# A decoder step on one core: early centring of three norms, and stages that begin on half of the rows

## The chip, the cores and the metric

The kernel runs on one core of one Trainium2 chip. The time is the device time of one execution in microseconds (us), and the metric is the median over runs. VectorE, ScalarE, TensorE and GpSimd (POOL) have their own instruction queues and meet at semaphores; SP issues most of the DMAs.

## The reference, cut to what matters

One inference step of a trunk of two layers for 304 tokens (272 of a prompt with its meta tokens, 32 samples), width 1024. Layer 0 is retention and mLSTM, then a SwiGLU of width 2816; layer 1 is gated DeltaNet and GLA, then a mixture of eight experts. After each half layer stands a norm over the width:

```python
def _layer_norm(x, g, b):
    xf = x.astype(jnp.float32)
    mu = xf.mean(-1, keepdims=True)
    var = jnp.square(xf - mu).mean(-1, keepdims=True)
    return ((xf - mu) * lax.rsqrt(var + LN_EPS) * g.astype(jnp.float32) + b.astype(jnp.float32)).astype(x.dtype)
...
x = _layer_norm(ALPHA * x + h, p['ln0_mix_g'], p['ln0_mix_b'])
f = _swiglu(x, p['ffn0_w_gate'], p['ffn0_w_up'], p['ffn0_w_down'])
x = _layer_norm(ALPHA * x + f, p['ln0_ffn_g'], p['ln0_ffn_b'])
```

Three of the four norms are touched: `n0m_` (after the mixer of layer 0), `n0f_` (after its SwiGLU) and `n1m_` (after the mixer of layer 1).

## The kernel before, in words

**Layout.** Activations stand transposed: the width lies in 8 row blocks of 128 partitions, the 304 tokens along the free dimension. xT, zT and mix are such arrays of 128 x 8 x 304. A mean over the width is therefore a sum over partitions and blocks, and TensorE makes it: a float32 matmul of each block with meanD, a 128 x 128 constant of 1/1024, all 8 into one bank of PSUM, which then holds the mean on every partition.

**Precision.** Large products are made of three: every weight and activation is split into a rounded high part (ScalarE, `*_hi`) and the rest (VectorE, `*_lo`), and `mm3` multiplies hi by hi, hi by lo and lo by hi (L615 to L617). So a weight tile goes DMA, ScalarE, VectorE, TensorE, and its two or three buffers come free when TensorE has finished an earlier tile.

**A norm before.** VectorE adds each product block to the residual (`residual0` L2227 for n0m, `add` L2288 for n0f, `residual1` L2237 for n1m). `ln_sum` (L735 to L741) sums those blocks on TensorE, some between the last products, the rest behind them. Then VectorE subtracts the mean in four pieces of two blocks (L2244), ScalarE squares each (L1530), `ln_var` (L743 to L751) runs 3 matmuls that only keep TensorE busy (`warm`, L733), 8 sums of squares, and 6 more warm ones. ScalarE makes 1/sigma by LN and EXP (L1535, L1536). VectorE multiplies half by half (L2249), applies gain and bias (L2256), and where a split product follows, ScalarE makes the high part of the result (L1542) and VectorE the low part (`x_lo`, L1978). Between centring and 1/sigma VectorE does work for the next stage (`prepare`): low parts of the first two gate/up weights at n0m (`ffn_first`, L2264), of the first two projection weights at n0f (`first_lo`, L1988), of the first expert weight at n1m (`unit_lo(0)`, L2598). At n1m ScalarE's `unit_hi(0)` (L1735) stands ahead of LN.

**What stands before and behind.** n0m: the output projection runs in units 36 to 39 of two blocks each, the mLSTM state updates between them (L680 on TensorE, `m_update` L2105 and L2107 on VectorE, ahead of `residual0` in its queue). The SwiGLU follows: 2 halves of 11 hidden units j (two banks each, gate and up, 8 blocks of x) and 8 down products d. Unit j waits for the hidden rows of unit j - 2 and, in effect, for its weights, whose high part ScalarE makes when unit j - 2 is complete on TensorE. n0f: the 8 down products are the ones before; the low part of down weight d + 2 stands ahead of `add(d)` in VectorE's queue, and ScalarE makes its high part when product d is complete. Behind it stand `narrow(1)` (gates, L609) and the 28 projection units `unit1`, with a convolution on VectorE (L2358 to L2366). n1m: `residual1` has `proj_lo(3)` ahead of blocks 2 and 3; behind the norm stand the router (L1251), its small chain on VectorE, the gather of tokens and `xg_lo` (L2680), then the experts.

All of this order is written out by hand, engine by engine.

Of the kernel before, what the change touches and what calls it, by code (L numbers as in the profile page):

```python
# [85 lines left out]
def build(nc, I, O):  # L86
# [75 lines left out]
    with ctx:  # L162
# [277 lines left out]
        LNB = {"n0m_": 2, "n0f_": 0, "n1m_": 4}  # L440

# [149 lines left out]
        def _(pe):  # L591
# [10 lines left out]
            def narrow(layer):  # L602
# [3 lines left out]
                for k in range(KT):  # L606
# [3 lines left out]
                last.then_inc(s("small_pe"), 1)  # L610
# [37 lines left out]
            def unit1(n):  # L648
# [5 lines left out]
                for k in range(KT):  # L654
                    last = mm3(PS[:, 6 + n % 2, 0:T], [w[0][:, k, :], w[1][:, k, :]], [x[0][:, k, :], x[1][:, k, :]], k == 0, k == KT - 1)
                last.then_inc(s("q_pe"), 1)
# [78 lines left out]
            def ln_sum(p, ks, ready, count):  # L735

                for k in ks:
                    pe.wait_ge(*at(ready, count - KT + k + 1))
                    last = mm(PS[:, LNB[p], 0:T], meanD, zT[:, k, :], start=k == 0, stop=k == KT - 1)  # L739
                if KT - 1 in ks:  # L740
                    last.then_inc(s(p + "mean"), 1)  # L741

            def ln_var(p):  # L743
                bank = 7 if LNB[p] < 6 else 4
                warm(3, bank)
                for k in range(KT):
                    if k % 2 == 0:
                        pe.wait_ge(*at(p + "sq", k // 2 + 1))
                    last = mm(PS[:, LNB[p] + 1, 0:T], meanD, mix[:, k, :], start=k == 0, stop=k == KT - 1)
                last.then_inc(s(p + "var"), 1)  # L750
                warm(6, bank)  # L751

            def mean_between(p, count):

                return lambda t: ln_sum(p, {1: range(4), 3: range(4, 6)}.get(t, ()), "b_ev", count)

            def ffn():
# [4 lines left out]
                def half(e, is_last):  # L762
                    for j in range(FT):
                        pe.wait_ge(*at("f0_lo", e * UN + (UC + j + 1)))
                        pe.wait_ge(*at("f0_hid_ev", e * FT + max(j, 1)))
                        for gu in range(2):
                            for k in range(KT):
                                if (j, gu, k) == (0, 0, 4):
                                    pe.wait_ge(*at("xlo", 6))
# [2127 lines left out]
```

## Time and profile before

| | us |
|---|---|
| median of 3 runs (lowest, highest) | 1496.48 (1495.94, 1501.11) |
| the profiled execution, its own time | 1487.38 |
| its span, first to last instruction | 1485.6 |
| TensorE matmul busy | 1404.6 (95%) |
| VectorE busy | 996.4 (67%) |
| ScalarE busy | 723.0 (49%) |
| mean granted TensorE clock | 0.969 |

Positions in time below are us from the start of the span. The profile ends a matmul by a model and lets matmuls overlap, so a matmul of 304 columns shows as 0.30 and the next starts 0.14 later. A value in square brackets behind a row is the time the engine stood idle before it, and what released it. The granted clock is a share of full speed: 1.00 is 2.4 GHz, 0.50 is 1.2 GHz.

### The profile page before, as it was taken

The numbers are of one execution on the slowest core, as the hardware profiler recorded it, in microseconds if no ns is written. First come the engines' busy times: TensorE is split into PE (matmuls) and PEld (weight loads), VectorE is DVE, ScalarE is ACT, GpSimd is POOL, SyncE is SP. The second block draws the span as 40 slices with busy tenths as digits, with TensorE's granted clock in tenths as the row PEclk, the third lists the DMA queues.
The fourth block names the chain that finished last, engine by engine and source line by source line (L and its number), as shares of the span: only waits on it lengthen the run. The fifth ranks groups of instructions, "written<-read, shape, count | busy, mean of one in ns | idle before, by whom it ended". The sixth has DMA issues, their size and how long they took to land.

```text
span 1485.6 us, 18615 instructions
## 1 busy us (share of the span) xinstructions
PE 1404.6 (95%) x8014; PEld 1202.4 (81%) x8014; DVE 996.4 (67%) x948; ACT 723.0 (49%) x608; POOL 256.8 (17%) x166
## 2 busy tenths in 40 slices
PE   7999997999999989999998897999999999999994
PEld 6898886799999788997667566888888888888882
DVE  4533466654454578662866756878888888888886
ACT  3434312433333467311221434767777677677771
POOL 0110303000000001000421040000000004356771
PEclk9999998999999999999798987999999999999997
DMA  6532732646443133212245275999999993400003
GB/s 248 162 102 86 238 100 77 222 141 192 145 132 114 39 98 102 80 54 58 66 140 183 83 266 219 370 384 382 380 371 392 385 377 141 170 15 15 16 15 101
DMA packets 80890, 254.81 MB, mean 172 GB/s; under 512 B 11568, under 2 KB 47700, under 8 KB 68008
## 3 DMA queue, kind: packets, MB, share of 16 engines
q1 hardware_dynamic: 66008, 224.53, 41.7%
q0 software_dynamic: 14800, 29.10, 6.4%
q8 instruction: 63, 1.03, 0.3%
q14 instruction: 19, 0.16, 0.0%
HBM read 306.09 MB, written 16.70 MB: 217 GB/s over the span
## 4 chain that ended last, share of the span: by engine, by line
PE 77%; DVE 11%; DMA 5%; ACT 4%; issue 3%; POOL 0%; POOLq 0%; SPq 0%; DVEq 0%; ACTq 0%
PE PS L615 11%; PE PS L617 10%; PE PS L616 10%; PE PS L1321 7%; PE PS L1319 7%; PE PS L1324 7%; DMA u_raw<-in_w_moe 4%; PE PS L595 3%; PE PS L1342 3%; PE PS L1346 3%; PE PS L1343 3%; PE PS L1021 2%; ACT u_hi L1735 1%; PE PS L733 1%; PE PS L739 1%
## 5 line engine op out<-in xcount | busy, mean ns | idle before, releaser
L2598 DVE TENSOR_TENSOR u_lo<-u_raw,u_hi 128x2816 fp32r<-128x2816 f32 x144 | 442.9, 3090 | 106.8 <-ACT u_hi L1735 106.5
L1735 ACT ACTIVATE u_hi<-u_raw 128x2816 fp32r<-128x2816 f32 x144 | 368.1, 2562 | 163.9 <-DMA u_raw<-in_w_moe 113.6
L615 PE MATMUL PS<-x_in_hi,p_hi 128*128 128x304 f32 x480 | 155.5, 324 | 10.7 <-DVE x_in_lo L1978 10.7
L1319 PE MATMUL PS<-u_hi,xg_hi 128*128 128x512 f32 x576 | 141.6, 378 | 4.9 <-DVE xg_lo L2680 2.5
L617 PE MATMUL PS<-x_in_hi,p_lo 128*128 128x304 f32 x480 | 146.2, 305 | 0.0
L616 PE MATMUL PS<-x_in_lo,p_hi 128*128 128x304 f32 x480 | 146.2, 305 | 0.0
L1321 PE MATMUL PS<-u_hi,xg_lo 128*128 128x512 f32 x576 | 142.5, 380 | 0.0
L1924 POOL DMA_INDIRECT u_raw<-in_w_moe,wpick x48 | 125.4, 2612 | 90.5 <-PE PS L1324 66.4
L1324 PE MATMUL PS<-u_lo,xg_hi 128*128 128x512 f32 x576 | 140.9, 377 | 0.0
L615 PE MATMUL PS<-x_out_hi,w_parts 128*128 128x304 f32 x416 | 127.5, 306 | 7.0 <-DVE x_out_lo L1978 7.0
L617 PE MATMUL PS<-x_out_hi,w_parts 128*128 128x304 f32 x416 | 126.5, 304 | 0.0
L616 PE MATMUL PS<-x_out_lo,w_parts 128*128 128x304 f32 x416 | 125.9, 303 | 0.0
L1319 PEld LDWEIGHTS PS<-u_hi,xg_hi 128*128 128x128 f32 x576 | 102.8, 189 | 27.3 <-DVE xg_lo L2680 3.3
L1321 PEld LDWEIGHTS PS<-u_hi,xg_lo 128*128 128x128 f32 x576 | 103.1, 191 | 21.6
L1324 PEld LDWEIGHTS PS<-u_lo,xg_hi 128*128 128x128 f32 x576 | 102.3, 190 | 21.2
L1993 DVE TENSOR_TENSOR p_lo<-p_raw,p_hi 128x1024 fp32r<-128x1024 f32 x40 | 50.1, 1256 | 102.5 <-ACT p_hi L1415 102.5
L1342 PE MATMUL PS<-u_hi,ht_hi 128*128 128x512 f32 (+1 forms) x288 | 107.5, 377 | 1.2 <-issue 1.2
L1343 PE MATMUL PS<-u_hi,ht_lo 128*128 128x512 f32 (+1 forms) x288 | 106.4, 373 | 0.0
L615 PEld LDWEIGHTS PS<-x_in_hi,p_hi 128*128 128x128 f32 x480 | 91.9, 192 | 17.4 <-DVE x_in_lo L1978 10.7
L616 PEld LDWEIGHTS PS<-x_in_lo,p_hi 128*128 128x128 f32 x480 | 92.0, 192 | 0.4
L617 PEld LDWEIGHTS PS<-x_in_hi,p_lo 128*128 128x128 f32 x480 | 91.8, 191 | 0.0
L2264 DVE TENSOR_TENSOR w_parts<-wring,w_parts 128x2048 fp32r<-128x2048 f32 x20 | 45.8, 2292 | 66.4 <-ACT w_parts L1553 66.4
(536 smaller groups left out, 2496.7 us busy)
## 6 DMA issues: line engine op xcount, KB each, us to landing
u_raw<-in_w_moe SPq DMA_DIRECT2D x96, 1408.0 KB, 8.3
p_raw<-in_w_first SPq DMA_DIRECT2D x40, 512.0 KB, 3.5
p_raw<-in_w_second SPq DMA_DIRECT2D x28, 512.0 KB, 3.5
dring<-in_ffn_w_down SPq DMA_DIRECT2D x8, 1408.0 KB, 7.4
wring<-in_ffn_w_gate SPq DMA_DIRECT2D x9, 1024.0 KB, 5.6
wring<-in_ffn_w_up SPq DMA_DIRECT2D x9, 1024.0 KB, 8.7
wring<-in_w_out SPq DMA_DIRECT2D x2, 2048.0 KB, 7.9
o_rows<-zT POOLq DMA_DIRECT2D x6, 512.0 KB, 6.8
```

What stands on the lines that cost most here:

```text
L615: mm(out, w[0], x[0], start=start, stop=False)
L616: mm(out, w[0], x[1], start=False, stop=False)
L617: return mm(out, w[1], x[0], start=False, stop=stop)
L1319: mm(PSf[:, a:a + w], x_hi, w_hi[:, a:a + w], start=k == 0, stop=False)
L1321: mm(PSf[:, a:a + w], x_lo, w_hi[:, a:a + w], start=False, stop=False)
L1324: last = mm(PSf[:, a:a + w], x_hi, w_lo[:, a:a + w], start=False, stop=k == GUK - 1)
L1342: mm(o, h[0][:, j, :], w_hi[:, a:a + w], start=j == 0, stop=False)
L1343: mm(o, h[1][:, j, :], w_hi[:, a:a + w], start=False, stop=False)
L1735: A(uhi[n % HIS][:], uraw[n % RAW][:], COPY).then_inc(s("u_hi"), 1)
L1924: pool.indirect_dma_start(uraw[n % RAW][:], None, w_rows, bass.IndirectOffsetOnAxis(ap=wpick[:, o, u:u + 1], axis=0), bounds_check=NE * UP ...
L1993: TT(plo[n % PRAW][:], praw[n % PRAW][:], phi[n % PHI][:].bitcast(F32), SUB).then_inc(s("a_lo"), 1)
L2598: TT(ulo[n % RAW][:], uraw[n % RAW][:], uhi[n % HIS][:].bitcast(F32), SUB).then_inc(s("u_lo"), 1)
```

## The change

**Early centring.** When blocks 0 to 3 are in zT, VectorE adds them in pairs (`ln_shift`), TensorE makes half the mean of these four blocks from the two sums (`ln_mean`), and VectorE subtracts twice that from blocks 0 to 3, and from blocks 4 to 7 of what the residual will still be added to (xT, or zT at n0f). Blocks 0 to 3 now have mean zero, so the remaining mean, delta, is the sum of blocks 4 to 7 alone (`ln_delta`). **Squares** are taken of the values without delta, and the variance is their mean less delta squared. Squares of blocks 0 to 5 are added on VectorE to two (`ln_squares`), so `ln_var` has four matmuls. The squares of n0f stand in the arena, since mix is still in use by a weight. **Order:** `ln_mean` waits behind product 4 (counted from 0) of the eight in all three norms.

**Next stages.** The low part of x follows each half at once. At n0m TensorE runs units j = 0 and j = 1 on row blocks 0 to 3 and then on 4 to 7; at n0f likewise the narrow product and units 0 and 1. One weight's low part stands ahead of the multiply (`first`), the second between the halves (`after`). At n1m neither `unit_hi(0)` nor `unit_lo(0)` stands in the norm; they follow it.

```diff
-            def ln_sum(p, ks, ready, count):
+            def ln_mean(p):
+
+                pe.wait_ge(*at(p + "pairs", 1))
+                for k in range(2):
+                    last = mm(PS[:, LNB[p], 0:T], meanD, SQ[p][:, 6 + k, :], start=k == 0, stop=k == 1)
+                last.then_inc(s(p + "mean"), 1)
+
+            def ln_delta(p, ks):
 
                 for k in ks:
-                    pe.wait_ge(*at(ready, count - KT + k + 1))
-                    last = mm(PS[:, LNB[p], 0:T], meanD, zT[:, k, :], start=k == 0, stop=k == KT - 1)
+                    if k == 4:
+                        pe.wait_ge(*at(p + "cent", 1))
+                    pe.wait_ge(*summed(p, k))
+                    last = mm(PS[:, LNB[p], 0:T], meanD, zT[:, k, :], start=k == 4, stop=k == KT - 1)
                 if KT - 1 in ks:
-                    last.then_inc(s(p + "mean"), 1)
-
-            def ln_var(p):
-                bank = 7 if LNB[p] < 6 else 4
-                warm(3, bank)
-                for k in range(KT):
-                    if k % 2 == 0:
-                        pe.wait_ge(*at(p + "sq", k // 2 + 1))
-                    last = mm(PS[:, LNB[p] + 1, 0:T], meanD, mix[:, k, :], start=k == 0, stop=k == KT - 1)
-                last.then_inc(s(p + "var"), 1)
-                warm(6, bank)
-
-            def mean_between(p, count):
-
-                return lambda t: ln_sum(p, {1: range(4), 3: range(4, 6)}.get(t, ()), "b_ev", count)
+                    last.then_inc(s(p + "delta"), 1)
+
+            def ln_var(p, fill):
+                pe.wait_ge(*at(p + "sq", 3))
+                mm(PS[:, LNB[p] + 1, 0:T], meanD, SQ[p][:, 6, :], start=True, stop=False)
+                pe.wait_ge(*at(p + "sum", 1))
+                for k in range(2):
+                    mm(PS[:, LNB[p] + 1, 0:T], meanD, SQ[p][:, k, :], start=False, stop=False)
+                pe.wait_ge(*at(p + "sq", 4))
+                mm(PS[:, LNB[p] + 1, 0:T], meanD, SQ[p][:, 7, :], start=False, stop=True).then_inc(s(p + "var"), 1)
+                warm(fill, 7 if LNB[p] < 6 else 4)
...
+                    if e == 0:
+                        for a in range(2):
+                            pe.wait_ge(*at("xlo", 5 + a))
+                            for j in range(2):
+                                pe.wait_ge(*at("f0_lo", UC + j + 1))
+                                for gu in range(2):
+                                    for k in range(4 * a, 4 * a + 4):
+                                        w = [gu_parts(j, part)[:, gu, k, :] for part in range(2)]
+                                        last = mm3(PS[:, 2 * j + gu, 0:T], w, [x[0][:, k, :], x[1][:, k, :]], k == 0, k == KT - 1)
+                                if a:
+                                    last.then_inc(s("f0_hid_pe"), 1)
+                    for j in range(0 if e else 2, FT):
...
-                        if is_last and d >= 2:
-                            ln_sum("n0f_", [d - 2], "f0_down_ev", 4 + FE * KT)
+                        if is_last and d == 4:
+                            ln_mean("n0f_")
+                        if is_last and d >= 6:
+                            ln_delta("n0f_", [[4], [5, 6]][d - 6])
...
+            BETWEEN = {38: lambda k: ln_mean("n0m_") if k == 3 else None,
+                       39: lambda k: ln_delta("n0m_", {6: [4, 5], 7: [6]}[k]) if k in (6, 7) else None}
             for n in range(36, 40):
-                out_unit(n, lambda d: OBANK[d], lambda d: OFREE[d])
+                out_unit(n, lambda d: OBANK[d], lambda d: OFREE[d], BETWEEN.get(n))
                 if n == 36:
                     m_state(2, [at("m_stu", 1)])
                 if n == 37:
                     m_state(3, [at("m_stu", 2)])
-                if n == 38:
-                    ln_sum("n0m_", range(2), "a_ev", 40)
-            ln_sum("n0m_", range(2, KT), "a_ev", 40)
-            ln_var("n0m_")
-            pe.wait_ge(*at("xlo", 5))
+            ln_delta("n0m_", [7])
+            ln_var("n0m_", 10)
             ffn()
 
 
-            narrow(1)
-            pe.wait_ge(*at("xlo", 8))
+            for a in range(2):
+                ks = range(4 * a, 4 * a + 4)
+                narrow(1, ks)
+                pe.wait_ge(*at("xlo", 7 + a))
+                unit1(0, ks)
+                unit1(1, ks)
...
+            def sums_between(t):
+                if t == 0:
+                    ln_mean("n1m_")
+                if t >= 2:
+                    ln_delta("n1m_", [[4, 5], [6]][t - 2])
...
+            def layer_norm(p, scaled, where=None, gain=None):
+                act.wait_ge(*at(p + "cent", 1))
+                A(SQ[p][:, 0:4, :], zT[:, 0:4, :], SQR).then_inc(s(p + "sq"), 1)
+                act.wait_ge(*summed(p, 5))
+                A(SQ[p][:, 4:6, :], zT[:, 4:6, :], SQR).then_inc(s(p + "sq"), 1)
+                for k in (6, 7):
+                    act.wait_ge(*summed(p, k))
+                    A(SQ[p][:, k, :], zT[:, k, :], SQR).then_inc(s(p + "sq"), 1)
                 if p == "n0f_":
                     tables()
-                squared()
-                act.wait_ge(*at(p + "var", 1))
-                link(A(mix[:, 1, :], PS[:, LNB[p] + 1, 0:T], LN, bias=LN_EPS))
-                A(mix[:, 0, :], mix[:, 1, :], EXP, scale=-0.5).then_inc(s(p + "rstd"), 1)
+                act.wait_ge(*at(p + "spread", 1))
+                link(A(SQ[p][:, 1, :], SQ[p][:, 3, :], LN, bias=LN_EPS))
+                A(SQ[p][:, 0, :], SQ[p][:, 1, :], EXP, scale=-0.5).then_inc(s(p + "rstd"), 1)
...
-            layer_norm("n1m_", False, squared=lambda: unit_hi(0))
+            layer_norm("n1m_", False)
+            unit_hi(0)
...
                 for d, b in enumerate([2, 3, 6, 4, 7, 0, 1, 5]):
+                    if d == 4:
+                        ln_shift("n0m_", xT, 1.0)
+                    if d == 7:
+                        ln_squares("n0m_", 0)
                     dve.wait_ge(*at("a_pe", 41 + d))
                     TT(zT[:, d, :], xT[:, d, :], PS[:, b, 0:T], ADD).then_inc(s("a_ev"), 1)
+                ln_squares("n0m_", 1)
...
+            def ln_shift(p, tail, unit):
+
+                dve.wait_ge(*summed(p, 3))
+                TT(SQ[p][:, 6:8, :], zT[:, 0:2, :], zT[:, 2:4, :], ADD).then_inc(s(p + "pairs"), 1)
                 dve.wait_ge(*at(p + "mean", 1))
-                for c in range(4):
-                    z = zT[:, 2 * c:2 * c + 2, :]
-                    TT(z, z, PS[:, LNB[p]:LNB[p] + 1, 0:T].to_broadcast([128, 2, T]), SUB).then_inc(s(p + "cent"), 1)
-                prepare()
+                shift = PS[:, LNB[p]:LNB[p] + 1, 0:T].to_broadcast([128, 4, T])
+                STT(tail[:, 4:8, :], shift, -2.0 / unit, tail[:, 4:8, :], MUL, ADD)
+                STT(zT[:, 0:4, :], shift, -2.0, zT[:, 0:4, :], MUL, ADD).then_inc(s(p + "cent"), 1)
+                dve.wait_ge(*at(p + "cent", 1))
+
+            def ln_squares(p, c):
+
+                dve.wait_ge(*at(p + "sq", c + 1))
+                add = TT(SQ[p][:, 0:2, :], SQ[p][:, 0:2, :], SQ[p][:, 2 + 2 * c:4 + 2 * c, :], ADD)
+                if c == 0:
+                    link(add)
+                else:
+                    add.then_inc(s(p + "sum"), 1)
+
+            def layer_norm(p, gain, after=lambda: None, first=lambda: None, where=None, n=0):
+
+                delta = PS[:, LNB[p]:LNB[p] + 1, 0:T]
+                dve.wait_ge(*at(p + "delta", 1))
+                CP(SQ[p][:, 2:3, :], delta)
+                link(TT(zT[:, 0:4, :], zT[:, 0:4, :], delta.to_broadcast([128, 4, T]), SUB))
+                link(TT(SQ[p][:, 2:3, :], SQ[p][:, 2:3, :], SQ[p][:, 2:3, :], MUL))
+                dve.wait_ge(*at(p + "var", 1))
+                TT(SQ[p][:, 3:4, :], PS[:, LNB[p] + 1:LNB[p] + 2, 0:T], SQ[p][:, 2:3, :], SUB).then_inc(s(p + "spread"), 1)
+                link(TT(zT[:, 4:8, :], zT[:, 4:8, :], delta.to_broadcast([128, 4, T]), SUB))
+                first()
                 dve.wait_ge(*at(p + "rstd", 1))
                 for c in range(2):
                     z = zT[:, 4 * c:4 * c + 4, :]
-                    TT(z, z, mix[:, 0:1, :].to_broadcast([128, 4, T]), MUL).then_inc(s(p + "zn"), 1)
-                    if c == 1 and where:
-                        dve.wait_ge(*at(p + "x", 1))
-                        x_lo(where, 0, xT, n)
+                    TT(z, z, SQ[p][:, 0:1, :].to_broadcast([128, 4, T]), MUL).then_inc(s(p + "zn"), 1)
                     dve.wait_ge(*at(p + "zn", c + 1))
                     for k in range(4 * c, 4 * c + 4):
                         g = VEC[gain + "_g"] + k
                         last = TSC(xT[:, k, :], zT[:, k, :], vec[:, g:g + 1], vec[:, g + 8:g + 9], MUL, ADD)
                     last.then_inc(s(p + "x"), 1)
-                if where:
-                    dve.wait_ge(*at(p + "x", 2))
-                    x_lo(where, 1, xT, n + 1)
+                    if where:
+                        dve.wait_ge(*at(p + "x", c + 1))
+                        x_lo(where, c, xT, n + c)
+                        if c == 0:
+                            after()
...
+                    if e == FE - 1 and d == 4:
+                        ln_shift("n0f_", zT, 1.0)
+                    if e == FE - 1 and d == 7:
+                        ln_squares("n0f_", 0)
+                        ln_squares("n0f_", 1)
...
+            layer_norm("n0m_", "mix0", ffn_second, ffn_first, "out", 5)
...
+            layer_norm("n0f_", "ffn0", lambda: unit1_lo(1), lambda: unit1_lo(0), "in1", 7)
...
-            for n in range(2, HIS):
+            for n in range(1, HIS):
                 unit_lo(n)
```

## Rows read from the trace of the kernel before

**Rows 1.** The page, part 4: the chain that ended last, by engine.
```profile
PE 77%; DVE 11%; DMA 5%; ACT 4%; issue 3%; POOL 0%; POOLq 0%; SPq 0%; DVEq 0%; ACTq 0%
```
**Rows 2.** Chain of waits around n0m: start, us, engine, what, line, count.
```profile
259.63 3.07 PE PS L739 x12
...
265.28 4.11 PE PS L749 x16
...
270.36 1.44 DVE zT L2249
...
277.39 1.44 DVE x_out_lo L1978
```
**Rows 3.** The same chain around n0f.
```profile
500.92 1.53 PE PS L739 x6
...
510.10 1.44 DVE zT L2249
```
**Rows 4.** The same chain around n1m.
```profile
820.18 2.06 PE PS L739 x8
...
828.36 3.09 DVE u_lo L2598
831.45 1.35 DVE zT L2249
...
837.20 2.21 PE PS L1251 x8
```
**Rows 5.** One line, VectorE's centring: durations in ns (lowest/median/highest), starts, shapes.
```profile
L2244 DVE TENSOR_TENSOR zT<-zT,PS x12: 777/779/789, 262.7 to 824.4; 128x608 f32<-128x608 f32 x12
```
**Rows 6.** Timeline, VectorE at n0m: start, duration, engine, line, operation, [idle before].
```profile
253.19 2.58 DVE L2227 TENSOR_TENSOR zT<-xT,PS 128x304 f32<-128x304 f32 x6
```
**Rows 7.** Timeline, TensorE at n0m.
```profile
253.33 0.41 PE L615 MATMUL PS<-x_out_hi,p_hi 128*128 128x304 f32 x1 [0.78 <-DVE stB L2107]
...
276.41 0.38 PE L615 MATMUL PS<-x_out_hi,w_parts 128*128 128x304 f32 x1 [1.89 <-DVE x_out_lo L1978]
```
**Rows 8.** Timeline at n0f, ScalarE (two rows) and VectorE (one row).
```profile
485.63 1.38 ACT L1575 ACTIVATE d_parts<-dring 128x1408 fp32r<-128x1408 f32 x1 [3.74 <-PE PS L617]
490.76 1.38 ACT L1575 ACTIVATE w_parts<-dring 128x1408 fp32r<-128x1408 f32 x1 [3.74 <-PE PS L617]
...
487.05 1.63 DVE L2297 TENSOR_TENSOR d_parts<-dring,d_parts 128x1408 fp32r<-128x1408 f32 x1 [3.12 <-ACT d_parts L1575]
```
**Rows 9.** Timeline, VectorE's residual blocks 2 to 4, then 5, at n1m.
```profile
809.03 1.23 DVE L2237 SCALAR_TENSOR_TENSOR zT<-xT,PS 128x304 f32<-128x304 f32 x3
811.49 0.47 DVE L2237 SCALAR_TENSOR_TENSOR zT<-xT,PS 128x304 f32<-128x304 f32 x1 [1.24 <-PE PS L617]
```
**Rows 10.** Timeline behind n0m, ScalarE (units 2 and 3), then VectorE (unit 2).
```profile
284.23 1.91 ACT L1553 ACTIVATE w_parts<-wring 128x2048 fp32r<-128x2048 f32 x1 [3.31 <-PE PS L617]
...
290.91 1.91 ACT L1553 ACTIVATE w_parts<-wring 128x2048 fp32r<-128x2048 f32 x1 [4.45 <-PE PS L617]
...
286.28 2.29 DVE L2264 TENSOR_TENSOR w_parts<-wring,w_parts 128x2048 fp32r<-128x2048 f32 x1 [7.46 <-ACT w_parts L1553]
...
289.37 0.47 DVE L2284 TENSOR_TENSOR hid_lo<-mix,hid_hi 128x304 fp32r<-128x304 f32 x1
```
**Rows 11.** Timeline, VectorE's first convolution behind n0f.
```profile
523.33 0.18 DVE L2358 COPY arena<-cst 128x24 f32<-128x24 f32 x1 [1.74 <-ACT arena L1672]
```
**Rows 12.** Timeline, VectorE's low part of the first tokens.
```profile
862.80 1.22 DVE L2680 TENSOR_TENSOR xg_lo<-PS,xg_hi 128x1024 fp32r<-128x1024 f32 x1 [1.52 <-ACT xg_hi L1739]
```
**Rows 13.** Waits between 500 and 560: who waited for whom, total, times, longest.
```profile
PE PS L595 <- DVE stB L2351: 4.2, 1, 4.2
```
**Rows 14.** Windows, TensorE alone: window, length, PE busy (matmuls), granted clock, DMA share, GB/s.
```profile
530.00:531.00 1.00, 1.00 (x10) 1.00 0.64 66
538.00:539.00 1.00, 1.00 (x5) 0.50 0.00 0
```
**Rows 15.** Windows, all: PE, PEld, DVE, ACT, POOL busy, granted clock, DMA share, GB/s.
```profile
232.00:240.00 8.00, 5.31 (x21) 5.31 (x22) 6.67 (x11) 1.18 (x1) 1.09 (x2) 0.50 0.14 40
```

More of the change, by code:

```diff
@@ L599, in row, with narrow @@
                 return ident[0:n, h:h + 1].to_broadcast([n, 128])
-            def narrow(layer):
+            def narrow(layer, ks=range(KT)):
                 pe.wait_ge(*at(("ld_wsm", "ld_l1")[layer], (16, 64)[layer]))
                 n = (36, 80)[layer]
-                for k in range(KT):
+                for k in ks:
                     if layer == 1 and k % 4 == 0:
@@ L609, in narrow @@
                     last = mm(PS[0:n, NARROW[layer], 0:T], wsm[layer][:, k, :], xT[:, k, :], start=k == 0, stop=k == KT - 1)
-                last.then_inc(s("small_pe"), 1)
+                if KT - 1 in ks:
+                    last.then_inc(s("small_pe"), 1)
             def mm3(out, w, x, start, stop):
@@ L646, in unit0, with unit1 @@
                         between(k)
-            def unit1(n):
+            def unit1(n, ks=range(KT)):
                 w, x = (phi[n % PHI], plo[n % PRAW]), xsplit["in1"]
@@ L653, in unit1 @@
                     pe.wait_ge(*q_evicted(n - 2))
-                for k in range(KT):
+                for k in ks:
                     last = mm3(PS[:, 6 + n % 2, 0:T], [w[0][:, k, :], w[1][:, k, :]], [x[0][:, k, :], x[1][:, k, :]], k == 0, k == KT - 1)
-                last.then_inc(s("q_pe"), 1)
+                if KT - 1 in ks:
+                    last.then_inc(s("q_pe"), 1)
             def out_unit(n, bank, free, between=None):
@@ L1022, in solve @@
                     last.then_inc(s("sv_pe"), 1)
-            for n in range(NU1):
+            for n in range(2, NU1):
                 unit1(n)
@@ L1241, in _ @@
             group(0, xsplit["out"], lambda t: [at("l_stu", 2)])
-            group(1, xsplit["out"], lambda t: [at("l_stu", 4)], between=mean_between("n1m_", 4 * GEND))
-            ln_sum("n1m_", [6, 7], "b_ev", 4 * GEND)
-            ln_var("n1m_")
+            def sums_between(t):
[3 more added lines that the diff above has]
+                    ln_delta("n1m_", [[4, 5], [6]][t - 2])
+            group(1, xsplit["out"], lambda t: [at("l_stu", 4)], between=sums_between)
+            ln_delta("n1m_", [7])
+            ln_var("n1m_", 7)
             pe.wait_ge(*at("ld_router", 32))
@@ L2271, in ffn_first, with ffn_second @@
                 hidden_lo(p, 0, 0)
-                hidden_lo(p, 0, 1)
+            def ffn_second():
+                hidden_lo("f0_", 0, 1)
             def ffn():
@@ L2309, in _ @@
             residual0()
-            layer_norm("n0m_", "mix0", ffn_first, "out", 5)
+            layer_norm("n0m_", "mix0", ffn_second, ffn_first, "out", 5)
             dve.wait_ge(*at("n0m_z", 1))
```

30 lines of the change are left out of this document (13 added, 17 removed), and 7 rows, old and new, of the table SHARED.

## The prediction

> **What bounds the kernel now.** I read the page's chain first: TensorE carries 77% of it and VectorE 11% [rows 1]. So a norm over the width costs what TensorE spends between its last product before the norm and its first product after it. I then read that chain in time around each of the three norms.
>
> n0m [rows 2]: the products end at 259.63; six sums of 0.51 us (3.07), three warm matmuls, eight sums of squares (4.11), and VectorE's first multiply by 1/sigma starts at 270.36. The second half of x_lo ends at 278.8. n0f [rows 3]: the products end at 500.92 and the multiply starts at 510.10; VectorE's first convolution, on the path behind it, starts at 523.33 [rows 11]. n1m [rows 4]: the products end at 820.18, the multiply starts at 831.45 (with a u_lo of 3.09 on the path), the router product resumes at 837.20. Those are stretches of 19.2, 22.4 and 17.0 us; the change works inside them and on what lies right before and behind.
>
> **Prices used.** One block sum on TensorE: 4.11/8 = 0.51 us. VectorE over 1216 columns: 1.43 [rows 2]. The same over 608: 0.78 [rows 5]. One residual block: 2.58/6 = 0.43 when several follow one another [rows 6], 0.47 alone. A scalar_tensor_tensor over 1216 columns with PSUM as one operand has no row; the 304-column one takes 0.47 [rows 9], so four of them bound it at 1.9 from above, and the 1216-column tensor_tensor at 1.43 from below. I take 1.45, since columns, not the instruction, set the other rows.
>
> **Step 1, the early mean.** It is no free insertion. TensorE is told to wait for "pairs" right behind product 4 of the products 0 to 7, VectorE makes pairs only after residual block 3, and product 5 and everything behind it on TensorE's queue waits.
>
> n0m: VectorE starts the residual at 253.19 [rows 6], block 3 is out at 254.95, pairs at 255.75, the two mean matmuls end at 256.85. TensorE started product 5 at 253.33 [rows 7]. Two sums stand before the last product's end in both versions, so its end moves by +3.5.
>
> n0f: VectorE's queue is worse placed. Ahead of residual block 4, and so of the pairs, stands the low part of down weight 6, whose high part ScalarE may make only when product 4 has ended. ScalarE starts it at 485.63; it takes 1.38 and VectorE's part 1.63 [rows 8]. The removed sums 0 and 1 put that start at 484.6, so TensorE idles 1.4 + 1.6 + 0.8, about 4.0 us, where it had no gap (products follow every 5.13 with one sum between [rows 8]). End of the last product: +4.0 + 1.02 (mean) + 0.51 (block 4) - 5 x 0.51 (old sums) = +2.9.
>
> n1m: residual blocks 2 and 3 can only start at 809.03, behind the low part of the fourth weight, while block 5 leaves at 811.49, right behind its product, and a product of 24 matmuls at 0.139 takes 3.34, so product 4 ended at 808.1 [rows 9]. Pairs are there at 810.7: TensorE idles 2.6. +2.6 + 1.02 + 1.02 - 4 x 0.51 = +2.6.
>
> **Step 2, the shorter tail.** After the last product there are now one or three block sums, four sums of squares, of which one waits for nothing, and on VectorE a copy, the head's shift (1.43), the square of delta, the variance, then the tail's shift (1.43), linked, before the multiply. The two additions of squares lie before the last product's end, except the second at n0m, which lies beside a sum.
>
> The sums of squares fall from eight to four; the ten or seven warm matmuls behind them (0.86 each: 2.58 for the three between 262.70 and 265.28 [rows 2]) end before the first product can start, except at n1m, where they hold the first router half by 0.9 us but not the second. No DMA is added, removed or moved past another. ScalarE's squares go beside the last products.
>
> n0m: products end 263.1, delta 264.2, then copy 0.47, shift 1.43, square 0.45, spread 0.46, tail 1.43, and one w_lo of 2.29 [rows 10] that used to lie, twice, under the sums of squares. Multiply at 270.7 against 270.36: the old cover is gone and VectorE's own queue is the bound. Nothing is gained up to here.
>
> n0f: delta 1.6 after the last product, variance 3.9, LN and EXP end at 5.35, but tail and the p_lo for unit 0 (1.2) last to 6.95. Multiply at +6.95 instead of +9.2.
>
> n1m: delta +1.1, spread +3.9, multiply +5.3, block 7 ready +11.1 = 833.9 against 837.15, since u_hi 0 and u_lo 0 left the path. Gain 3.2.
>
> **Step 3, starting on four blocks.** At n0m the first x_lo comes 5.0 after the multiply, at 275.6, and TensorE runs 48 products of it until 282.4 (0.139: the 48 of a unit take 290.91 - 284.23 = 6.68 [rows 10]). The other x_lo now stands behind w_lo 1 and ends at 283.1. Unit 0 is complete at 286.4 instead of 283.9, unit 1 at 289.8. But unit 2 needs weights and the hidden rows of unit 0, which begin when unit 0 is complete: ScalarE 284.23 to the last VectorE piece at 289.84 is 5.6 us [rows 10], 5.75 with the start. After: 292.2. Unit 2 used to start at 290.6. This stage loses 1.7 us; what is gained on half rows goes into a stall one unit later.
>
> At n0f units 0 and 1 start early, but the chain behind the norm then runs on VectorE (convolution, gates), whose first convolution waited until 523.33, 22.4 after the last product [rows 11]. Now x_lo ends at +18.4, p_lo 2 and the gate rows last to +21.5. Gain 0.9 against a start 2.9 later: +2.0.
>
> At n1m the u_lo that left the norm reappears: three, not two, stand before the first tokens' low part, where VectorE had 1.52 to spare [rows 12]. 3.05 - 1.52 = +1.5 on the first expert product. With the 3.2: -1.7.
>
> **Sum.** +1.7 + 2.0 - 1.7 = +2.0 us at full clock.
>
> **The clock.** Before, TensorE idled 4.2 us in front of L595 [rows 13]; before it 10 matmuls stand in 1 us at granted clock 1.00, behind it 5 at 0.50, which is 1.2 GHz instead of 2.4 [rows 14]. A dozen of them and some transposes ran so before the clock rose: 13 x (0.25 - 0.139) is about 1.5 us. n0f's new gap (4.0) is nearest to that row, n0m's (252.4 to 255.8, 3.4) is near; n1m's 2.6 is nearer to the gap of 1.89 us at 276.4, behind which a product still takes 0.38 and no more [rows 7]. I take two: +3.0; the bounds are none and three of the dear price below. Total **+5.0 us**.
>
> The Trainium skill, "TensorE: Matmul & The Clock Gate", Part 1 (the HAM clock gate), says that how many matmuls run at the low level differs between runs of the same kernel. One trace can't show that. By it the sum is no fixed +5.0 but moves between +2.0 and +6.5 from run to run.
>
> Against the profiled execution (1487.38) that is 1492.4. The three runs shown have a median 9.1 higher, with no stage to put that to, so I add the difference to the median: 1496.48 + 5.0 = 1501.5.
>
> **Rivals.**
>
> *The stalls are not there* (pairs ready when TensorE asks, or the wait falls under something I missed). For it: at n0m VectorE was late only through the state update; against: the order of queues is fixed in the code. n0m: multiply at 267.3, unit 2 at 288.9, -1.7. n0f -0.9. n1m -3.2 - 2.6 + 1.5 = -4.3. No clock loss. Total -6.9: 1489.6. It doesn't reach 0.5%. Chance 0.14.
>
> *The clock falls at each inserted wait and stays low longer* (slower). Place: behind ln_mean in the three norms. Price: between 232 and 240 the trace has 21 matmuls, all at granted clock 0.50 [rows 15]: 21 x 0.11 = 2.3 us. Three times 1.5 to 2.3 is 4.5 to 6.9, total +6.5 to +8.9: 1503.0 to 1505.4, taken as 1504.5. It decides once an idle stretch of 2.6 us (n1m) is enough to lower the clock. Chance 0.26. The same page of the Trainium skill, section on HAM oscillation, tells of a kernel whose every wait between tiles brought the low clock back; that is this rival.
>
> *The change does not shorten the tail at n1m* since VectorE's new small steps on delta, each linked to the one before, eat the 3.2: total +8.2, 1504.7. For it: five steps stand there now where four were. Against: what leaves the path, u_lo alone, is 3.09 [rows 4]. Chance 0.10.
>
> The forecast has 0.50.
>
> **The numbers.** About 0.5% (7.5 us) is what a measurement of this kernel can tell from no change. Forecast and first rival lie inside; the second lies a little more than half above +7.5, the third half, and repeated runs, which spread by 5 us, carry a tenth of the forecast over it: 0.14 + 0.05 + 0.05 = 0.24 slower. Faster 0.07 (half of the first rival, with noise), same 0.69. The range goes from -5, a first rival with some of the stalls, to +10.5, the dear end of the second and that noise: 1491.5 to 1507.
>
> **What would show it.** In the changed profile: TensorE idle before the pair sums of 3.4, 4.0 and 2.6 us, released by VectorE's pairs; granted clock 0.50 right behind the first two; multiply of n0m still near 270.7 (later by what the clock takes); an idle of 2.4 us before unit 2 of the feed-forward; u_lo x3 before xg_lo, with no idle ahead of xg_lo. Wrong if TensorE runs through the pair sums, or if unit 2 starts right behind unit 1.

## The result, and the profile after

| | before | changed |
|---|---|---|
| median of the comparison (7 runs each) | 1496.21 | 1504.79 |
| lowest and highest | 1488.16, 1501.11 | 1503.37, 1507.94 |
| ratio of changed to before, 95% interval | | 1.0067 (1.0042 to 1.0091) |
| profiled execution, and its span | 1487.38, 1485.6 | 1503.51, 1501.7 |
| mean granted clock | 0.969 | 0.963 |

The change costs 8.6 us by the medians and 16.1 us by the spans of the two traces. The difference between these two numbers is a finding of its own, below. The page of the changed kernel, parts 1 and 4, beside [rows 1]:

```profile
PE 1399.3 (93%) x7972; PEld 1199.8 (80%) x7972; DVE 1016.1 (68%) x966; ACT 722.9 (48%) x608; POOL 248.4 (17%) x166
...
PE 74%; DVE 12%; DMA 5%; ACT 4%; issue 4%; POOL 0%; POOLq 0%; SPq 0%; DVEq 0%; ACTq 0%
```

TensorE is busy 5.3 us less and the span is 16.1 us longer, so time went into waits. TensorE's waits over the whole changed kernel (who waited for whom: total, times, longest), those that are new or longer:

```profile
PE PS L1354 <- issue: 6.1, 1, 6.1
PE PS L749 <- DVE mix L2291: 5.8, 2, 3.1
...
PE PS L749 <- DVE arena L2291: 3.9, 1, 3.9
PE PS L758 <- DVE zT L2286: 2.8, 1, 2.8
...
PE PS L624 <- DVE hid_lo L2357: 2.5, 1, 2.5
```

L749 is ln_mean, and L2291 VectorE's pair sum: the three idles in front of the early mean are 3.1 (n0m), 3.9 (n0f) and 2.6 us (n1m, the rest of 5.8). L758 is ln_delta at n1m, L1354 the first expert product (2.4 before), L624 unit 2 of the feed-forward. Between these rows stands one more that is longer, L603 waiting for stA at 748 us (4.4, before 1.2). It is no loss: TensorE's work behind it is as late against before (10.5 us) as the work ahead of it, so some matmul records are missing there.

**n0m, chain of waits of the changed kernel**, to be read beside [rows 2] and [rows 10]:

```profile
254.94 0.80 DVE mix L2291
255.79 1.29 PE PS L749 x4
...
263.73 0.79 PE PS L758 x2
...
269.03 2.29 DVE w_parts L2335
271.33 1.35 DVE zT L2321
...
282.39 1.44 DVE x_out_lo L2017
283.87 0.41 PE PS L624
...
287.56 1.92 ACT w_parts L1591
289.61 2.29 DVE w_parts L2335
```

The multiply is at 271.3 (before 270.4), the second x_lo ends at 283.8 (278.8), and the chain leaves TensorE at 287.5 for ScalarE and VectorE, which it never did in this stage before: unit 2 waits for the hidden rows of unit 0.

**n0f, timeline of TensorE**, then of ScalarE and VectorE, beside [rows 3, 8]. The value in brackets is the idle before:

```profile
491.20 2.39 PE L749 MATMUL PS<-arena,cc 128*128 128x304 f32 x4 [3.89 <-DVE arena L2291]
492.95 0.90 PE L624 MATMUL PS<-hid_hi,w_parts 128*128 128x304 f32 x1
...
487.41 1.38 ACT L1613 ACTIVATE d_parts<-dring 128x1408 fp32r<-128x1408 f32 x1 [3.25 <-PE PS L626]
...
488.81 1.63 DVE L2375 TENSOR_TENSOR d_parts<-dring,d_parts 128x1408 fp32r<-128x1408 f32 x1 [2.62 <-ACT d_parts L1613]
490.36 0.78 DVE L2291 TENSOR_TENSOR arena<-zT 128x608 f32<-128x608 f32 x1
```

The path of the forecast: high part, low part, pair sum, 3.89 us of TensorE idle. Windows of TensorE around it (window, length, busy, granted clock):

```profile
486.00:491.00 5.00, 1.31 (x10) 0.89 0.52 204
491.00:496.00 5.00, 4.80 (x15) 0.50 0.00 0
496.00:501.00 5.00, 5.00 (x35) 0.93 0.00 0
```

**n1m, timeline of the changed kernel**: ScalarE's squares, VectorE's sum of squares and last residual block, TensorE's sum of that block:

```profile
835.08 1.22 ACT L1564 ACTIVATE mix<-zT 128x1216 f32<-128x1216 f32 x1 [17.86 <-PE PS L626]
...
836.33 1.62 DVE L2301 TENSOR_TENSOR mix<-mix 128x608 f32<-128x608 f32 x2 [5.13 <-ACT mix L1564]
837.87 0.47 DVE L2286 SCALAR_TENSOR_TENSOR zT<-xT,PS 128x304 f32<-128x304 f32 x1
...
838.38 1.38 PE L758 MATMUL PS<-zT,cc 128*128 128x304 f32 x2 [2.83 <-DVE zT L2286]
```

ScalarE starts its first square 8.7 us after VectorE had the centred blocks (826.4), and only when the last product is done. The last product ends at about 834.8 and VectorE starts its residual block at 837.87, 3.0 us later. Nothing in the prediction says this.

**Where the 16.1 us lie.** Starts of the same instructions in both traces, as differences between neighbours. The landmarks are: the last state update before n0m, the low part of gate/up weight 4, the last residual block of n0f, the first convolution, the last low part ahead of n1m, the last residual block of n1m, the router logits' copy, the first expert product, the end. The third column is a second trace of the kernel before (run r_before).

| stretch | before | before, again | changed | changed - before |
|---|---|---|---|---|
| n0m and the first units | 48.8 | 49.6 | 51.4 | +2.6 |
| to the last block of n0f | 201.4 | 201.4 | 207.2 | +5.8 |
| n0f to the first convolution | 22.4 | 22.4 | 21.3 | -1.1 |
| layer 1 up to the low part | 283.5 | 291.6 | 286.5 | +3.0 |
| to the last block of n1m | 13.4 | 13.4 | 20.6 | +7.2 |
| n1m to the logits | 20.0 | 20.1 | 15.8 | -4.3 |
| to the first expert product | 23.9 | 22.4 | 26.2 | +2.4 |
| experts and end | 621.4 | 619.3 | 621.8 | +0.4 |

What lies before the first landmark differs from trace to trace by up to 5.4 us, with no edit there, so single traces are compared below by their stretches and not by their spans. In layer 1 the first convolution is 7.4 us late, and so are the first transposes behind it (544.46 against 537.02): the +3.0 of that row falls wholly behind the transposes.

### The profile page after: what moved, and what is told of

It is laid out like the page before. It is cut to its first block, busy times and chain, and to the rows that moved or that the text cites. A ratio compares the mean times of both kernels' runs of the same rounds, so it can differ in the third digit from the quotient of the medians.

```text
span 1501.7 us, 18565 instructions
## 1 busy us (share of the span) xinstructions
PE 1399.3 (93%) x7972; PEld 1199.8 (80%) x7972; DVE 1016.1 (68%) x966; ACT 722.9 (48%) x608; POOL 248.4 (17%) x166
## 4 chain that ended last, share of the span: by engine, by line
PE 74%; DVE 12%; DMA 5%; ACT 4%; issue 4%; POOL 0%; POOLq 0%; SPq 0%; DVEq 0%; ACTq 0%
PE PS L624 10%; PE PS L626 9%; PE PS L625 9%; PE PS L1354 7%; PE PS L1356 7%; PE PS L1359 7%; DMA u_raw<-in_w_moe 4%; PE PS L1377 3%; PE PS L1378 3%; PE PS L1381 3%; PE PS L603 3%; PE PS L1050 2%; ACT u_hi L1773 1%; PE PS L743 1%; DVE mix L2762 1%
## 5 line engine op out<-in xcount | busy, mean ns | idle before, releaser
L624 PE MATMUL PS<-x_in_hi,p_hi 128*128 128x304 f32 x480 | 156.7, 326 | 10.5 <-DVE x_in_lo L2017 10.5
L1354 PE MATMUL PS<-u_hi,xg_hi 128*128 128x512 f32 x576 | 142.3, 380 | 8.6 <-issue 6.1
L624 PE MATMUL PS<-x_out_hi,w_parts 128*128 128x304 f32 x416 | 128.2, 308 | 8.8 <-DVE x_out_lo L2017 6.3
L1963 POOL DMA_INDIRECT u_raw<-in_w_moe,wpick x48 | 120.2, 2503 | 93.6 <-PE PS L1359 62.6
L1354 PEld LDWEIGHTS PS<-u_hi,xg_hi 128*128 128x128 f32 x576 | 103.6, 191 | 30.8 <-issue 6.3
L1359 PEld LDWEIGHTS PS<-u_lo,xg_hi 128*128 128x128 f32 x576 | 102.4, 190 | 21.3
L624 PEld LDWEIGHTS PS<-x_in_hi,p_hi 128*128 128x128 f32 x480 | 92.9, 194 | 18.3 <-DVE x_in_lo L2017 11.5
```

What stands on the lines that cost most here:

```text
L624: mm(out, w[0], x[0], start=start, stop=False)
L1354: mm(PSf[:, a:a + w], x_hi, w_hi[:, a:a + w], start=k == 0, stop=False)
L1359: last = mm(PSf[:, a:a + w], x_hi, w_lo[:, a:a + w], start=False, stop=k == GUK - 1)
L1963: pool.indirect_dma_start(uraw[n % RAW][:], None, w_rows, bass.IndirectOffsetOnAxis(ap=wpick[:, o, u:u + 1], axis=0), bounds_check=NE * UP ...
```

## The experiments

All ratios are to the kernel before, in runs on the same chip. The changed kernel was timed only in the comparison above, so what an edit gains over it is taken here from two ratios; the 95% interval of such a difference is about 5 us to either side. Theory A was mine after the result: the cost sits at the three norms as the table has it.

**1. The kernel before again.** No edit.

> The kernel before, once more, for a second trace. Theory A (the extra time of the change sits at the three norms): the stretches at the norms are those of its first trace, 259.6 to 278.8, 500.9 to 523.3 and 820.2 to 837.2 (19.2, 22.4, 17.0 us, each within 0.5), and whatever sets its median 9 us above the first profiled execution lies elsewhere, in the granted clock. Rival B: the norms themselves vary by some us from execution to execution. Time 1492 to 1500, ratio 1.000.

Measured: 1495.4 us, ratio 1.001 (0.9987 to 1.0033). The three norms' stretches are the same to 0.1 us, but for the one at n0m (+0.8), where the granted clock fell once, for a few us, behind an idle of 1.89 us. Layer 1 takes 8.1 us longer. It begins with the idle of [rows 13]; windows of TensorE of the first trace, then of the second:

```profile
545.00:555.00 10.00, 10.00 (x60) 1.00 0.23 82
...
575.00:585.00 10.00, 9.81 (x75) 1.00 0.34 105
```

```profile
545.00:555.00 10.00, 10.00 (x37) 0.66 0.16 59
...
575.00:585.00 10.00, 10.00 (x49) 0.59 0.01 2
```

Same code, same start of the stage within 0.3 us: in one execution 60 and 75 matmuls in 10 us, in the other 37 and 49. My forecast was laid on a trace whose layer 1 was 8 us luckier.

**2 to 4. One norm undone at a time.** Each restores at one norm the code before, its first units of the next stage included.

```diff
-            layer_norm("n0m_", "mix0", ffn_second, ffn_first, "out", 5)
+            layer_norm_before("n0m_", "mix0", lambda: (ffn_first(), ffn_second()), "out", 5)
...
-            layer_norm("n0f_", "ffn0", lambda: unit1_lo(1), lambda: unit1_lo(0), "in1", 7)
+            layer_norm_before("n0f_", "ffn0", lambda: (unit1_lo(0), unit1_lo(1)), "in1", 7)
...
-            layer_norm("n1m_", "mix1")
-            unit_lo(0)
+            layer_norm_before("n1m_", "mix1", lambda: unit_lo(0))
+            unit_lo(1)
```

(and so on TensorE and ScalarE; layer_norm_before is the function of the kernel before).

> The changed kernel with n0m and the first feed-forward units as before. Theory A: unit 2 of the feed-forward starts 2.6 us earlier, as the two traces showed, and no more; time 1502.2 (-2.6). Rival B (n0m sets off a lower clock further on, or gains that hide a cost): it moves by less than 1 us or by more than 4.

> The changed kernel with n0f and the start of layer 1 as before. Theory A: the idle of 3.9 us in front of the pair sums and the lower clock behind it go, and the first convolution starts 4.8 us earlier; with the lower clock behind the gate rows up to 7.8. Time 1497 to 1500. Rival B: the idle alone counts and the clock doesn't, -2.0 us, 1502.8.

> The changed kernel with n1m as before. Theory A: it costs 5.7 us in the changed trace (offset from 10.4 us before it to 16.1 at the end), so -5.7, 1499.1. Rival B (my forecast of this norm): it gains 1.7 at full clock and loses at most 1.5 by the clock, so nothing to +2, 1505 to 1507.

| run | median | ratio, interval | what its trace shows |
|---|---|---|---|
| u_n0m | 1500.12 | 1.0057 (1.0032 to 1.0081) | n0m stretch 48.8 (changed 51.4); the rest as changed, to n0f 206.2 |
| u_n0f | 1504.40 | 1.0062 (1.0036 to 1.0089) | to n0f 201.5, n0f 22.4, but layer 1 291.6 (and n0m 53.0, to the first expert product 27.8) |
| u_n1m | 1498.60 | 1.0041 (1.0017 to 1.0064) | 13.4, 20.1, 23.9 as before |

The traces give back what theory A said at n0m (48.8 for 51.4) and n1m (57.3 for 62.6 over its three stretches). The times tell less. Against the changed kernel's 1.0067 the three ratios are lower by 1.5, 0.7 and 3.9 us (n0m, n0f, n1m), each within the 5 us of the interval, so no single norm is shown by its time alone. Undoing n0f is the odd case: its 5.8 us come back in the trace, and 5.1 of them are lost again in layer 1, which falls to the low-clock pattern of the second trace of before. Neither theory foresaw that. The cost of n0f is in the norm; whether it shows in the total hangs on the clock in layer 1. From the first transposes there to the low part ahead of n1m, the traces with the changed n0f and no fill take 272.8 to 273.0 us in five cases, 275.9 in one (run 8) and 277.5 in one (moved, run 10); the three with the old n0f take 269.8, 277.9 and 277.9. So neither form of n0f is tied to one pattern.

**5. Fill the idle in the kernel before.**

```diff
                 if n == 3:
+                    warm(4, 4)
                     pe.wait_ge(*at("g_rows", 1))
```

> The kernel before with four warm matmuls (3.4 us) in front of the wait for the gate rows at 533 us. Theory A: what spreads the kernel before by 13 us from run to run is the granted clock behind that 4.2 us idle; its two traces need 269.8 and 277.9 us from the first transposes there to the last w_lo at 807 us. With the idle filled this stretch is near 270 in each run, and the median falls by 3 to 7 us. Rival B: the spread has another source, the fill is off the path, no change beyond 0.2%.

Measured: 1487.85 us, ratio 0.9953 (0.9925 to 0.9981). From the first transposes to the low part ahead of n1m it needs 268.3 us, where the two traces of the kernel before need 269.8 and 277.9. Windows of TensorE:

```profile
535.00:545.00 10.00, 9.19 (x51) 1.00 0.24 77
545.00:555.00 10.00, 10.00 (x60) 1.00 0.24 82
```

Four matmuls that compute nothing make the kernel before 0.5% faster. That the low clock behind this idle is a loss is shown. The runs still spread over 14.6 us (1481.42 to 1496.02), so it is not the only source of the spread: that part of theory A fell. One trace can't say whether the stretch is near 270 in each run.

**6. The early mean one product later**, at all three norms.

```diff
-            BETWEEN = {38: lambda k: ln_mean("n0m_") if k == 3 else None,
+            BETWEEN = {38: lambda k: ln_mean("n0m_") if k == 7 else None,
...
-                        if is_last and d == 4:
+                        if is_last and d == 5:
...
-                if t == 0:
+                if t == 1:
                     ln_mean("n1m_")
```

> The changed kernel with ln_mean one product later in all three norms (behind product 5). Nothing else changes. Theory A: the idles in front of the pair sums (3.1, 3.9 and 2.6 us) and the lower clock behind two of them go; part of the cost comes back as later residual blocks. n0m multiply 1.5 us earlier, n0f last product 5 us earlier, n1m last product 4 us earlier: 10 us in these stretches, and 1494 to 1500 in all, since the later stretch moves with the clock. Rival B: the waits only move, to the products behind (VectorE's 2.9 us of shifts stand before block 4), gain under 3 us.

Measured: 1491.05 us, ratio 0.9986 (0.996 to 1.0012): by the ratios 12 us faster than the changed kernel, and not to be told from the kernel before. That is more than the 10 us expected, and the median lies below the range of theory A. TensorE's waits in it:

```profile
PE PS L758 <- DVE zT L2286: 2.8, 1, 2.8
...
PE PS L758 <- DVE zT L2270: 0.5, 1, 0.5
PE PS L749 <- DVE mix L2291: 0.4, 1, 0.4
```

Of 9.6 us of idle in front of L749, 0.4 are left. To the last block of n0f it needs 200.4 us (207.2 changed, 201.4 before), to the last block of n1m 16.5 (20.6, 13.4). The granted clock does not fall at n0f. Rival B (the waits only move on) is out: 0.5 us reappears, at n0m. The 2.8 us in front of L758 are ScalarE's wait at n1m (run 7), as before the edit. The early place of the mean is the largest single cause of the loss.

**7. ScalarE's wait at n1m, and the order of the low parts.**

```diff
-            act.wait_ge(*at("b_pe", 4 * GEND))
             layer_norm("n1m_", False)
+            act.wait_ge(*at("b_pe", 4 * GEND))
             unit_hi(0)
...
-            for n in range(1, HIS):
+            for n in range(1, HIS - 1):
                 unit_lo(n)
             tokens_lo(0)
+            unit_lo(HIS - 1)
```

The wait protects the arena, into which unit_hi writes; the squares of n1m go to mix and don't need it.

> The changed kernel, n1m alone edited: ScalarE's wait for all eight products stands behind the norm (ahead of u_hi) and not before it, and u_lo 3 stands behind the first tokens' low part. Theory A: ScalarE squared nothing before the last product, which held VectorE's last residual block and delta by 3 us; that and 1.6 us of the late xg_lo go. Stretch from the last w_lo to the router logits 3 us shorter, from there to the first expert product 1.5 shorter; -4.5 in all, 1500. Rival B: the squares are hidden and tokens' gather bounds, less than 1 us.

Measured: 1498.06 us, ratio 1.0028 (1.0006 to 1.005), by the ratios 5.8 us faster than the changed kernel. Timeline, ScalarE's first square and VectorE's last block and last steps, beside the fence of n1m above:

```profile
826.19 1.22 ACT L1564 ACTIVATE mix<-zT 128x1216 f32<-128x1216 f32 x1 [9.19 <-DVE zT L2295]
...
830.90 1.61 DVE L2301 TENSOR_TENSOR mix<-mix 128x608 f32<-128x608 f32 x2
834.87 0.47 DVE L2286 SCALAR_TENSOR_TENSOR zT<-xT,PS 128x304 f32<-128x304 f32 x1 [2.35 <-PE PS L626]
...
865.78 6.08 DVE L2672 TENSOR_TENSOR u_lo<-u_raw,u_hi 128x2816 fp32r<-128x2816 f32 x2
871.78 1.22 DVE L2754 TENSOR_TENSOR xg_lo<-PS,xg_hi 128x1024 fp32r<-128x1024 f32 x1
```

Counted from the low part ahead of n1m, the squares stand 8.7 us earlier, and the last block leaves with its product. The two stretches of n1m together: 32.3 us, against 36.4 changed and 33.4 before. Of the 4.1 us gained, 2.8 lie up to the last block and 1.3 behind it, where the changed kernel's granted clock falls a second time (0.66 over 838 to 843, behind the 2.83 us idle in front of L758) and this one's doesn't. To the first expert product it takes 23.8 instead of 26.2. Theory A was right in both (-4.1 and -2.4 for -3 and -1.5). The run holds two edits; they are told apart by place, the wait in the stretches of n1m, the order of the low parts in the stretch behind.

**8. Unit 0 alone by halves.**

```diff
-                            for j in range(2):
+                            for j in range(1):
...
-            layer_norm("n0m_", "mix0", ffn_second, ffn_first, "out", 5)
+            layer_norm("n0m_", "mix0", lambda: None, ffn_first, "out", 5)
+            ffn_second()
```

(ScalarE's SILU of unit 0 also waits for the second low part, with whose source it shares memory.)

> The changed kernel with only unit 0 of the feed-forward split by halves of the rows; unit 1 runs whole behind it and its w_lo behind the second x_lo. Theory A: unit 0 is complete 2.2 us earlier, at 285.0, its hidden rows too, and unit 2 starts at 291.7 instead of 293.3: -1.6 us. Rival B: TensorE just idles before x_lo as before the change and unit 2 starts no earlier than 293.

Measured: 1506.11 us, ratio 1.0073 (1.0044 to 1.0103): no gain in the time. In the trace, from the multiply at n0m to the low part of weight 4 it takes 29.4 us, against 31.0 changed and 29.2 before: the 1.6 us are there. Layer 1 from the first transposes took 275.9 us in this trace instead of 272.8, by the granted clock (0.83 instead of 0.91 over the first 60 us), which is more than the gain. A loss of 1.6 us is shown by the trace alone, not by the time.

**9. The fill in the changed kernel**, `warm(6, 4)` at the place of run 5.

> The changed kernel with six warm matmuls in front of the wait for the gate rows, where it idles 6.3 us. Theory A (the granted clock sets the stretch from there to the last w_lo): 272.8 us becomes 268.3, as in the kernel before with its fill; median 4.5 us down, 1500. Rival B: the changed kernel's stretch has its 272.8 from waits, not from the clock; it stays above 272.

Measured: 1504.01 us, ratio 1.0065 (1.0043 to 1.0086). The stretch takes 269.5 us instead of 272.8, and the mean granted clock over its first 60 us is 0.97 instead of 0.91, so the clock made the difference there; but the ratio hardly moved (1.0067 to 1.0065). The 268.3 of theory A is not quite reached, since the clock still falls once. Neither expectation holds in the total; the trace backs theory A for the stretch. That trace is of the fastest of the eight executions.

**10 and 11. The four moves together, and with the fill.** `moved` is runs 6, 7 and 8 in one kernel, `best` adds the six warm matmuls.

> The changed kernel with four places moved: ln_mean one product later, unit 0 alone by halves, ScalarE's wait behind n1m, u_lo 3 behind the first tokens. Theory A: the stretches add: n0m as before the change, n0f 2 us shorter than before, n1m 3 to 4 shorter; 1487 to 1491, ratio 0.995. Rival B: the parts overlap and nothing is left beyond the late mean alone, 0.998 to 0.999.

> The kernel moved with six warm matmuls in front of the wait for the gate rows. Theory A: both gains add, ratio 0.990 to 0.992 (1480 to 1484), faster than the kernel before with its fill (0.995). Rival B: the clock drops elsewhere instead and it ends near the fill alone, 0.995.

Measured: moved 1483.28 us, ratio 0.9916 (0.9893 to 0.9939); best 1479.64 us, ratio 0.9891 (0.9865 to 0.9916). Both ratios are below those of every single edit, and moved is faster than theory A had it (1487 to 1491): n1m is 5.3 us shorter than before where 3 to 4 were expected. That came although its trace has the low clock in layer 1 (277.5 us). The intervals of moved and best overlap, so what the fill adds to moved is likely (3.6 us between the medians of six runs each) but not shown. Timeline of best at n1m, VectorE, where one run of residual blocks follows the shifts without a gap:

```profile
812.94 1.43 DVE L2297 SCALAR_TENSOR_TENSOR xT<-PS,xT 128x1216 f32<-128x1216 f32 x1 [1.82 <-PE PS L749]
814.28 1.41 DVE L2298 SCALAR_TENSOR_TENSOR zT<-PS,zT 128x1216 f32<-128x1216 f32 x1
815.73 1.23 DVE L2289 SCALAR_TENSOR_TENSOR zT<-xT,PS 128x304 f32<-128x304 f32 x3
816.98 1.62 DVE L2304 TENSOR_TENSOR mix<-mix 128x608 f32<-128x608 f32 x2
820.97 0.47 DVE L2289 SCALAR_TENSOR_TENSOR zT<-xT,PS 128x304 f32<-128x304 f32 x1 [2.37 <-PE PS L626]
```

Stretches of best against before: n0m 48.9 (48.8), to n0f 200.5 (201.4), n0f 21.3 (22.4), n1m together 28.2 (33.4), to the first expert product 22.3 (23.9).

## Why the prediction was right, point by point

**In total.** 1501.5 was forecast and 1504.8 measured, inside 1491.5 to 1507; the move by the medians is +8.6 where +5.0 stood. It lies beyond the half per cent, on the side that had 0.24. So the size was under-called, and the agreement is in part luck. Trace against trace the change costs 16.1 us where +5.0 stood, three times as much. The range held because the trace that I worked from was a fast one: of 97 timed executions of the kernel before five are faster, and the second trace is 8.1 us slower in layer 1. The median of the kernel before lies 8.8 us above its trace, that of the changed kernel only 1.3 above its own. The 9.1 us that I added "with no stage to put that to" have that stage, in the second trace.

**Step 1, the early mean: right.** Idles of 3.4, 4.0 and 2.6 were forecast, 3.1, 3.9 and 2.6 measured, each released by the pair sum. The price of the shift, which had no row, was 1.42 to 1.43 us for 1216 columns; I took 1.45. Run 6 shows the mechanism by taking it away: TensorE's wait goes from 9.6 to 0.4 us.

**Step 2 at n0m and n0f: right.** Multiply at n0m 271.2 against 270.7. n0f's gain behind the last block is 1.1 against 0.9.

**Step 2 at n1m: wrong.** The step that failed is "ScalarE's squares go beside the last products". At n1m ScalarE's queue has a wait for all eight products ahead of its part of the norm. Before, it cost nothing, as the centring came later anyway; the change lets the squares depend on less, and the old wait becomes the bound. The two stretches of n1m were to be 3.2 us shorter, with the 2.6 later of step 1 already counted (block 7 ready at 833.9 instead of 837.15), and came out 2.9 longer, a miss of 6.1 us. Of these, 3.0 are the last residual block behind ScalarE's squares, and 1.7 and 1.3 are the two falls of the clock there, priced at nothing. Run 7 moves the wait and gains 4.1, the second fall of the clock included; what remains against the forecast, 2.0, is about the first. I had listed the code ahead of the pair sums on VectorE's queue, and not what stands ahead of the squares on ScalarE's.

**Step 3 at n0m: right in kind, small in size.** +1.7 forecast, +2.6 measured. The wait of unit 2 was forecast at 2.4 and is 2.5 us; the rest came along the chain: the multiply 0.5 late, the second x_lo 0.7, the end of unit 0 0.9. Run 8 takes the split of unit 1 away and gets 1.6 back in the trace.

**Step 3 behind n1m: right.** +1.5 forecast for the third u_lo; run 7 gets 2.4 us back with the order changed, clock included.

**The clock: the term was mis-sized and misplaced.** I priced two drops at 1.5, behind n0m and n0f. In the changed trace there is none at n0m, one at n0f that costs 2.8 (5.8 less 2.97 of the step), and two at n1m: about 1.7 behind the early mean (its last product is 4.3 late where 2.6 is the step's) and 1.3 behind the idle in front of L758. I had taken an idle of 2.6 for harmless, since behind the 1.89 at 276.4 no product was slow; that was one trace. Behind the same 1.89 us the clock fell in the second trace of before and in that of run 5 (19 matmuls at 0.57 over 276 to 280, and 22 at 0.66 over 277 to 282). Then comes what I left out: the stage behind n0f, where the idle in front of the gate rows grows from 4.2 to 6.3 us:

```profile
PE PS L603 <- DVE stB L2425: 6.3, 1, 6.3
```

TensorE has more done when it gets there and VectorE is the bound, so the gain of starting early is turned into a longer idle. The longer idle itself costs nothing (the transposes stand 13.7 us behind the first convolution in both traces). What costs is the clock behind it: over the 60 us from the transposes on, the mean granted clock is 0.91, against 0.97 in the first trace of before, and the stage is 3.0 us longer. In the second trace of before it is 0.81, and against that one the stage is 5.1 us shorter. The rival of the clock (a fall at each inserted wait, 1504.5) met the time. It met the places in part: n0f and n1m in every trace with these waits, n0m in three of six, and the fall behind the gate rows it did not have.

The rival of the absent stalls is out. The rival of a tail that doesn't shorten at n1m named the right norm and the wrong cause: the new links on VectorE cost what I took (0.47, 1.41, 0.48), the wait of ScalarE was not among them. Its 1504.7 is as near to the measured time as the rival of the clock, by chance.

**Still open.** Why the changed kernel's runs spread over 4.6 us and those of before over 13, and why run 9 wins 3.3 us in its trace and next to nothing in its ratio. One trace for each kernel can't tell; a pattern of clock drops over many traces would be needed.

## What to carry to other kernels

When work is made to depend on less, look up on each engine's queue what stands ahead of it: a wait that was free because its answer was always there becomes the bound (n1m's squares, 4.1 us with the clock). An insertion on the bounding engine is priced by the other engine's queue at that place, and one product later the same code had almost no idle (0.4 us instead of 9.6). Before arguing from one trace, ask whether its stages are typical; here one stage differed by 8 us between two executions of the same kernel, as much as the whole change. And a harmless idle in one trace is no proof that such an idle is harmless.

## What the runs showed of the hardware

The length of TensorE's idle did not decide alone whether the granted clock fell. Behind the 3.1 us idle at n0m it stayed at 1.00 in the changed trace, and behind the 2.6 us idle at n1m it fell:

```profile
256.00:260.00 4.00, 4.00 (x27) 1.00 0.91 243
...
821.00:826.00 5.00, 4.81 (x20) 0.66 1.01 428
```

Counted over all thirteen traces, it fell with the 3.9 us idle at n0f in six of six, with the 3.1 at n0m in three of six, with the 2.6 at n1m in six of six, and with an idle of 2.4 us some 35 us behind the first transposes of layer 1, which every trace has, in four of thirteen.

At half rate matmuls follow one another every 0.25 us instead of 0.14 (second trace of before, 276 to 279). Behind one and the same idle of 4.2 us, layer 1 of the kernel before cost 269.8 or 277.9 us from the first transposes on, and about half of the difference lies some 40 us further on (575 to 585, clock 1.00 or 0.59), behind that idle of 2.4 us. Over all traces the stretch goes roughly with the clock of its first 60 us:

| traces | mean granted clock, first 60 us | stretch, us |
|---|---|---|
| run 5 (fill) | 1.00 | 268.3 |
| before; run 9 (fill) | 0.97 | 269.8; 269.5 |
| best (fill) | 0.94 | 271.3 |
| changed, u_n0m, u_n1m, run 6, run 7 | 0.91 | 272.8 to 273.0 |
| u_n0f; moved; run 8 | 0.84; 0.84; 0.83 | 277.9; 277.5; 275.9 |
| before, again | 0.81 | 277.9 |

The last two rows are the four traces with the fall behind the 2.4 us idle. In all four the clock had also fallen some 10 us behind the transposes and stayed at half rate for 6 to 7 us; in the nine others that fall lasted 3 to 4 us or was not there. How one fall and the next hang together was not tried.
